# Final-state stores of SSD and mLSTM: issued and waited for by ScalarE instead of SyncE

### What does this kernel compute?

```python
def mixer(u, lp, ssd_s0, ml_C0, ml_n0, ml_m0):
    ...
    y_f, s_f = ssd_chunked(xs, dt[:, :, 0], A[0], Bm, Cm, ssd_s0[:, 0])
    y_b, s_b = ssd_chunked(_flip(xs), _flip(dt[:, :, 1]), A[1], _flip(Bm), _flip(Cm), ssd_s0[:, 1])
    ...
    h_f, C_f, n_f, m_f = mlstm_chunked(q, k, v, ig[:, :, 0], fg[:, :, 0], ...)
    h_b, C_b, n_b, m_b = mlstm_chunked(_flip(q), _flip(k), _flip(v), ...)
    ...
    out = (jax.nn.sigmoid(g_ssd) * y_ssd + jax.nn.sigmoid(g_ml) * y_ml) @ lp['w_out']
    new_states = (jnp.stack([s_f, s_b], axis=1), jnp.stack([C_f, C_b], axis=1),
                  jnp.stack([n_f, n_b], axis=1), jnp.stack([m_f, m_b], axis=1))
    return out, new_states

def reference(...):
    h_ctx, st = trunk_layer(h_ctx, mod_ctx, lp, zero_states, False)   # its final states are outputs
    h_lat, _ = trunk_layer(h_lat, mod_lat, lp, cached, True)          # starts from cached states
    ...
    return (y_prompt, y_sample, new_state_ssd, new_state_mlstm_C, new_state_mlstm_n, new_state_mlstm_m)
```

### What was edited?

The two stores, with the wait for VectorE's copy ahead of each and the wait for their landing behind it, move from the end of SyncE's stream to the end of ScalarE's stream in the same block. The semaphores and their values stay as they were.

```diff
--- before.py
+++ after.py
@@ -1374,9 +1374,6 @@
             for u in range(SG, SG + LINE_RING):
                 load_line(sp, scr, f, u)
             sp.dma_start(f["z"][:, :, :], scr["z"]).then_inc(f["z_in"], 16)
-            sp.wait_ge(st_used, 2)
-            sp.dma_start(o["ssd"], fin[:, :, :]).then_inc(o["stored"], 16)
-            sp.wait_ge(o["stored"], STORED["ssd"])
 
         @block.tensor
         def _(pe):
@@ -1447,6 +1444,9 @@
                         m = act.activation(bo[:, j % 2, d, :], tr[n % 2][:, 2, 0:256], ACT.Copy,
                                            scale=const(k, name, n=1, i=j))
                     m.then_inc(bo_ready, 1)
+            act.wait_ge(st_used, 2)
+            act.dma_start(o["ssd"], fin[:, :, :]).then_inc(o["stored"], 16)
+            act.wait_ge(o["stored"], STORED["ssd"])
 
         @block.gpsimd
         def _(pool):
@@ -1943,9 +1943,6 @@
                     sp.dma_start(f["inter"][64 * half:64 * half + 64, c - 1, :, :],
                                  over_rows(scr["inter"][c - 1][half:16:2, :], 64)).then_inc(f["inter_in"][c - 1], 16)
             sp.dma_start(f["og"][:, :, :], scr["o"]).then_inc(f["og_in"], 16)
-            sp.wait_ge(st_used, 2)
-            sp.dma_start(o["ml"], fin[:, :, :, :]).then_inc(o["stored"], 16)
-            sp.wait_ge(o["stored"], STORED["ml"])
 
         @block.tensor
         def _(pe):
@@ -2012,6 +2009,9 @@
                     for d, name in enumerate(("before", "after")):
                         m = act.activation(ko[:, j % 2, d, :], tr[:, n % 2, :], ACT.Copy, scale=const(k, name, n=1, i=j))
                     m.then_inc(ko_ready, 1)
+            act.wait_ge(st_used, 2)
+            act.dma_start(o["ml"], fin[:, :, :, :]).then_inc(o["stored"], 16)
+            act.wait_ge(o["stored"], STORED["ml"])
 
         @block.gpsimd
         def _(pool):
```

### Where does the old version spend its time?

How to read it: one execution, slowest core, us unless ns; L and a number is a source line. 1 busy time by engine, 2 the same in 40 slices (tenths; PEclk the granted TensorE clock), 3 DMA queues, 4 the chain that set the end, 5 groups by cost and what they waited for, 6 DMA issues and landing times. The chain is left out here.

```text
span 1018.4 us, 14660 instructions; the slowest of 8 cores (1009.1 to 1018.4 us)
## 1 busy us (share of the span) xinstructions
PE 871.4 (86%) x5579; PEld 770.7 (76%) x5579; DVE 537.1 (53%) x921; ACT 449.6 (44%) x910; POOL 170.9 (17%) x170
## 2 busy tenths in 40 slices
PE   4599999989999999999988278747479698999997
PEld 2278999978988999988865268636369697898895
DVE  2534457575223334301005176437875857999997
ACT  4343433222134744412112472328564447777674
POOL 0400000000000111110124020204234520111110
PEclk9799999999998999999999587768779999999999
DMA  8832544554545677713228454465145334566670
GB/s 263 266 124 90 171 127 136 164 171 164 171 161 196 178 219 225 218 42 91 85 87 192 126 120 160 125 176 154 46 148 197 123 118 166 206 230 232 223 248 24
DMA packets 69238, 162.02 MB, mean 159 GB/s; under 512 B 6608, under 2 KB 32608, under 8 KB 68528
## 3 DMA queue, kind: packets, MB, share of 16 engines
q1 hardware_dynamic: 63472, 140.17, 45.1%
q0 software_dynamic: 5696, 20.91, 5.3%
HBM read 140.69 MB, written 20.36 MB: 158 GB/s over the span
## 5 line engine op out<-in xcount | busy, mean ns | idle before, releaser
L1024 DVE TENSOR_TENSOR wl<-raw,wh 128x1024 fp32r<-128x1024 f32 x58 | 71.0, 1226 | 186.3 <-ACT wh L904 186.2
L273 PE MATMUL acc<-uh,wh 128*128 128x274 f32 (+3 forms) x616 | 165.2, 323 | 2.5 <-issue 2.5
L273 PE MATMUL acc<-uh,wl 128*128 128x274 f32 (+3 forms) x616 | 162.8, 319 | 0.0
L273 PE MATMUL acc<-ul,wh 128*128 128x274 f32 (+3 forms) x616 | 162.8, 319 | 0.0
L273 PEld LDWEIGHTS acc<-uh,wh 128*128 128x128 f32 x616 | 115.0, 192 | 17.1 <-issue 16.9
L273 PEld LDWEIGHTS acc<-ul,wh 128*128 128x128 f32 x616 | 116.0, 191 | 0.0
L273 PEld LDWEIGHTS acc<-uh,wl 128*128 128x128 f32 x616 | 115.6, 191 | 0.0
L904 ACT ACTIVATE wh<-raw 128x1024 fp32r<-128x1024 f32 x58 | 61.4, 1060 | 113.7 <-DMA raw<-in_w_in_ch 105.8
L2595 PE MATMUL acc_o<-a_hi,wh_o 128*128 128x274 f32 x192 | 59.4, 310 | 13.1 <-DVE a_lo L2621 10.9
L3024 DVE SCALAR_TENSOR_TENSOR y<-gp,par,y 128x128 f32<-128x128 f32 (+1 forms) x176 | 66.9, 389 | 3.4 <-ACT gp L2919 1.4
L2595 PE MATMUL acc_o<-a_lo,wh_o 128*128 128x274 f32 x192 | 57.2, 298 | 0.0
(11 more groups left out here) (415 smaller groups left out, 1900.5 us busy)
## 6 DMA issues: line engine op xcount, KB each, us to landing
raw<-in_w_in_ch SPq DMA_DIRECT2D x53, 512.0 KB, 5.1
raw_u<-in_w_up SPq DMA_DIRECT2D x44, 512.0 KB, 4.5
raw<-in_w_ada SPq DMA_DIRECT2D x38, 512.0 KB, 6.5
raw<-in_w_o SPq DMA_DIRECT2D x24, 512.0 KB, 4.4
raw_d<-in_w_down SPq DMA_DIRECT2D x22, 512.0 KB, 4.5
scr_xbc<-branch POOLq DMA_DIRECT2D x10, 576.0 KB, 8.8
raw<-scr_xbc SPq DMA_DIRECT2D x9, 640.0 KB, 6.7
wa<-in_w_ada SPq DMA_DIRECT2D x10, 512.0 KB, 12.1
```

Of the source, the lines that this page charges most:

```text
L273: ins = pe.matmul(acc[:, bank, 0:n], w, act[:, kt, t0:t0 + n], start=(kt == 0 and s), stop=(last_k and e))
L1024: dve.tensor_tensor(lo, w, hi.bitcast(F32), ALU.subtract).then_inc(lo_done, 1)
```

### What were the times without the change?

| | |
|---|---|
| time, median of 3 runs | 1020.78 us |
| span of the profiled execution, slowest core (core 4) | 1018.4 us |
| spans of the 8 cores | 1009.1 to 1018.4 us |
| TensorE busy | 871.4 us (86%) |
| VectorE busy | 537.1 us (53%) |
| ScalarE busy | 449.6 us (44%) |
| GpSimd busy | 170.9 us (17%) |
| HBM traffic over the span | 158 GB/s |
| transfers in 555 to 560 us: mean busy share of the 16 DMA engines, rate | 0.92, 184 GB/s |
| the same in 660 to 665 us | 1.00, 283 GB/s |

### Faster or slower?

The edit saved 1.1% of the run time.

The kernel with both stores on ScalarE takes 1009.66 us, median of 4 runs (1009.23 to 1010.95), where the kernel before takes 1020.71 us beside it (median of 4). The ratio is 0.9891, 95% interval 0.9873 to 0.9909: 11.05 us less, 1.1%, faster but by less than 2%. In the profiled executions the spans of the eight cores went from 1009.1-1018.4 us (mean 1013.1) to 994.7-1009.1 us (mean 1002.2).

A forecast was written before the change was run, and what follows sets the result against it. The prediction took SyncE's waits for the two final-state stores, 20.9 us together, as the bound; gains of 8.7 and 5.1 us sum to 13.8, taken as about 15, giving 1006 us, range 1000 to 1013.

The forecast's parts named there:

- What bounds the kernel there: End of both states parts: SyncE's waits for the store's landing, 13.0 us SSD and 7.9 us mLSTM, all on the path.
- The SSD term: End of SSD states: store lands at 564.4 instead of 573.1, taking 10.3 us as dful's load did; gain 8.7 us.
- The cap on the SSD gain: End of SSD states: GpSimd needs dful and ends at 561.88, the part can't end before; gain at most 11.2 us.
- The mLSTM term: End of mLSTM states: ScalarE free at 664.33, store lands at 674.6 instead of 679.7; gain 5.1 us, at most 8.3.
- the floor: End of mLSTM states: SyncE issues og until 671.36 anyway, so the part can't end sooner; gain at most 8.3 us.
- The step from 13.8 to "about 15": Both parts' gains, 13.8 us, raised to about 15, since only traffic already in flight at ScalarE's issue can delay the store.
- Little would come back as a wait: Next parts: early-issued loads (bc, qk, line0) are needed first, z and og later, so little gain returns as a wait.
- The other side: Queues share saturated transfers: dful and first operands late, both parts end as before, forward part stalls 2 us; 1023 us.
- Why the store gains by ScalarE: End of SSD states: ScalarE's store leaves some 4 us sooner and does not stand behind z and the lines.

### Why was the prediction right in direction, and which of its terms missed?

The forecast was 1006 us in a range of 1000 to 1013; the kernel takes 1009.66 us, 11.05 us less than before instead of the nearly 15 forecast. The main cause of the 11.05 us gained is that both stores are issued several us sooner, and the SSD store no longer behind a 1,096 KB load, while the landing of each had been the last thing that its part waited for. Counted from the first transpose of the SSD states, on the mean of the eight cores, that store is issued at 28.9 us instead of 31.8, and the next part starts 11.6 us after its issue instead of 14.5; that makes the 5.7 us by which the part shrank (46.2 to 40.5 us). The mLSTM store is issued 19.9 us into its part instead of 28.4, and the part went from 37.2 to 30.5 us. With the SSD store alone moved the kernel's time fell by 0.44%, with the mLSTM store alone by 0.64%, with both by 1.09%.

- What bounds the kernel there, SyncE's waits of 13.0 and 7.9 us for the landing: held. With SyncE rid of them, both parts shrank, and with the stores issued by ScalarE but not waited for until the next parts the kernel took 1000.80 us, 1.7% below before.
- The SSD term was mis-sized. It had 8.7 us, by letting the store land 10.3 us after its issue, as the 512 KB load of dful did. The part gained 5.7 us (6.3 us with that store alone). The landing took 11.2 us on the mean of the cores (11.6 us to the next part), and the issue came 28.9 us into the part, where 27.9 had been read from one core. The rest of the miss is that the cost was read on that core too: there the part took 47.5 us before, 1.2 us above the mean.
- The cap on the SSD gain, 11.2 us because GpSimd's work on dful ends the part, named the wrong event. With the stores issued by ScalarE and the wait for their landing moved into the next parts, the SSD part took 34.2 us, 12.0 us less than before and past the cap; the next part starts 0.56 us after VectorE's last instruction on seven of the eight cores, while GpSimd's last one is still running.
- The mLSTM term was too small, and its last event the wrong one. It had 5.1 us with the landing as the end, 10.3 us after the issue; the part gained 6.7 us (7.3 with that store alone). ScalarE's wait for the landing was over 7.7 us after the issue on the mean of the cores. The end is SyncE's issue of og, a 1,096 KB load for the next part, which the prediction held for the floor only: on all eight cores the forward part starts 0.45 to 0.50 us after that issue ends, and it did so too when nobody waited for the store.
- The step from 13.8 to "about 15" had no row behind it and went the wrong way. The two parts gave 12.4 us in the profiled executions. 1.9 us of that was lost ahead of the SSD states, where the change does nothing and where the five other kernels with a changed store and the one without stores started at 521.4 to 522.6 us, as before (522.3); that is spread between executions. The mean span of the cores fell by 10.9 us, as the kernel's time did.
- Little would come back as a wait: held. The SSD forward part took 69.1 us before and 68.5 after, the mLSTM one 67.2 both times.
- The other side, later operands and both parts ending where they did: did not happen. The stores' traffic costs too little to be seen; without the stores at all the kernel took 1001.61 us, and with them issued but not waited for 1000.80 us.
- Why the store gains by ScalarE was half understood. The prediction had it leave sooner and escape the loads of z and the lines (the 1,096 KB load and the six line loads at the end of SyncE's stream). Leaving sooner is what counts, not the second queue: with both stores kept on SyncE's queue but issued ahead of the line loads the kernel took 1002.31 us, ratio to before 0.9810 [0.9756, 0.9865], where ScalarE's stores gave 0.9891 [0.9873, 0.9909], the SSD store issued 25.6 us into the part and the next part 11.7 us behind it. With the stores on SyncE directly ahead of z and og, where the SSD store is issued no sooner than before, only 2.0 and 2.8 us came in the two parts, ratio 0.9932; from the end of the store's issue to the next part it was 11.2 us there and 11.2 us with ScalarE, against 12.7 us behind z before the change.

The Trainium skill, DMA: Bandwidth & Descriptors, section "Issuing engines are not separate DMA queues", says that transfers started by ScalarE, SyncE or GpSimd end up on the same 16 DMA engines and interleave. By that, a store moved to ScalarE gains only by the time at which it is issued. The runs agree: 11.6 us from issue to the next part on ScalarE's queue, 11.7 us on SyncE's.

What was not tried is a load of og issued sooner or by another engine, which would show how much of the mLSTM part's last 5.0 us (from the start of VectorE's last instruction) is SyncE's issue alone.

### What carries over to other kernels?

Where a part ends on a wait for a store's landing, look first at when its data were ready: here `fin` had been ready for some 20 us (VectorE's copies start at 536.2 and 536.8 us, the store was issued at 557.99 us on that core), and two moved lines in the same queue (1002.31 us) did more than another engine's queue (1009.66 us; the intervals of the ratios, 0.9756 to 0.9865 and 0.9873 to 0.9909, do not meet; of the difference the SSD part shows 3.2 us, and the rest stays open). Count the issuing engine's own time as work on the path, as its issue can be what ends a part; and after a wait is removed, ask each end of a part again which event now comes last.

### What did the runs show of the hardware?

- The issue of a transfer is not a fixed cost for SyncE, and it goes by the place more than by the transfer. Where the load of og stood directly behind the inter loads its issue kept SyncE 1.7 to 5.7 us, over all cores and runs; with the mLSTM store put between them it took 0.43 or 0.44 us on all eight cores, and the store's issue 2.2 to 5.4 us, where the store behind og had taken 0.43 us. Six line loads took 3.8 to 7.7 us. In 655 to 660 us after the change the mean busy share of the DMA engines was 1.01, in 665 to 668 us, during the issue of og, 1.07 (by this measure about 1 is busy throughout).
- ScalarE's queue issues a store before the instructions ahead of it have ended: on core 4 the mLSTM store went out at 659.05 us, the last ScalarE instruction ran from 659.63 to 660.31 us.
- In this kernel, whose blocks are opened with `no_gpsimd_drain=True`, the meeting of the engines at the end of a part does not wait for GpSimd's last instruction to finish: with nobody waiting for the stores that instruction ended at 557.83 us on core 4, and the next part had started at 557.36 us.
- The 512 KB SSD store took 11.2 us to land from its issue by ScalarE, 11.6 us to the next part with some 0.5 us between the last arrival and that part's first instruction; the 516 KB mLSTM store took 7.7 us. The Trainium skill, Perfetto Trace Analysis, section "DMA Instruction — HWDGE (DVE, Sync)", adds that the last descriptor bumps the semaphore only once the write ahead of it is confirmed, and that this can be long where the target is HBM; no run here parts that share from the transfer.
